# First token group's mix, residual and selection in two passes, tile 0 alone and then tile 1 with the samples

**Trace summary.** The page is one execution under the profiler, slowest core; times in us unless marked ns, Lnnn a source line. Parts: engine busy times, 40 slices in busy tenths (PEclk is TensorE's granted clock), DMA queues, the critical chain, the costliest instruction groups (busy, mean ns, idle before and its releaser), DMA issues.

```text
span 4632.5 us, 46600 instructions
## 1 busy us (share of the span) xinstructions
PE 3420.3 (74%) x16090; PEld 1698.3 (37%) x16090; DVE 2766.8 (60%) x6603; ACT 933.6 (20%) x2008; POOL 2399.4 (52%) x2391
## 2 busy tenths in 40 slices
PE   7989989778979889696989789798763333433455
PEld 4555755445535544253444345443320000000000
DVE  3443411789876754677776767554787667664420
ACT  3552210124522210012444423100110000000000
POOL 0000000134476646555777666565567777777775
PEclk9998999889989889898999999899875555555566
DMA  8774452577798999999999999899999999999998
GB/s 319 277 270 173 172 158 82 220 290 267 266 374 343 370 355 414 378 390 369 393 395 396 326 352 368 343 384 412 349 370 420 419 405 419 420 400 420 420 420 330
DMA packets 445320, 1580.59 MB, mean 341 GB/s; under 512 B 48328, under 2 KB 87624, under 8 KB 434720
## 3 DMA queue, kind: packets, MB, share of 16 engines
q0 software_dynamic: 342688, 1298.29, 71.6%
q1 hardware_dynamic: 100496, 277.67, 16.2%
q10 hardware_dynamic: 1904, 1.65, 0.1%
HBM read 1527.99 MB, written 49.43 MB: 341 GB/s over the span
## 4 chain that ended last, share of the span: by engine, by line
PE 41%; DMA 19%; DVE 18%; POOL 11%; issue 7%; ACT 3%; SPq 0%; DVEq 0%; ACTq 0%; POOLq 0%
DMA peer_v_ring<-in_peer_v,expertsT 11%; PE wide L1832 8%; POOL peer_v_ring L2429 6%; PE wide L2133 5%; PE bank L2486 5%; DVE peer_u_ring L2587 5%; DMA peer_u_ring<-in_peer_u,experts 5%; POOL peer_u_ring L2421 5%; PE wide L753 3%; PE wide L1404 3%; PE wide L1392 3%; PE wide L818 2%; PE bank L1832 2%; PE wide L763 1%; PE wide L828 1%
## 5 line engine op out<-in xcount | busy, mean ns | idle before, releaser
L2421 POOL DMA_INDIRECT peer_u_ring<-in_peer_u,experts x1089 | 1114.8, 1024 | 789.6 <-DVE peer_u_ring L2587 502.6
L2486 PE MATMUL bank<-peer_v_ring,peer_lone 128*32 128x512 f32 x4356 | 801.7, 811 | 822.3 <-DMA peer_v_ring<-in_peer_v,expertsT 745.0
L2429 POOL DMA_INDIRECT peer_v_ring<-in_peer_v,expertsT x1089 | 1105.6, 1015 | 444.9 <-issue 289.4
L2587 DVE SCALAR_TENSOR_TENSOR peer_u_ring<-peer_u_ring,wide 128x1024 f32<-128x1024 f32 x680 | 815.5, 1218 | 427.7 <-DMA peer_u_ring<-in_peer_u,experts 410.0
L2486 PEld LDWEIGHTS bank<-peer_v_ring,peer_lone 128*32 128x32 f32 x4356 | 108.7, 123 | 1368.0 <-issue 1330.9
L2587 DVE SCALAR_TENSOR_TENSOR peer_u_ring<-peer_u_ring,peer_h 128x1024 f32<-128x1024 f32 x409 | 490.9, 1219 | 25.7 <-SPq L274 16.2
L1404 PE MATMUL wide<-w_ring,hT 128*128 128x256 f32 x1152 | 268.8, 392 | 6.4 <-DVE gla_v L1729 6.4
L753 PE MATMUL wide<-hT,w_ring 128*128 128x384 f32 x768 | 269.2, 499 | 5.6 <-DVE sb_hide L2690 3.1
L2133 PE MATMUL wide<-mT,w_ring 128*128 128x384 f32 x768 | 268.7, 500 | 3.2 <-SPq L274 3.2
L2390 POOL MEMSET peer_lone<- 128x1087 f32 x1 | 1.0, 1004 | 496.5 <-SPq L274 496.5
L1404 PEld LDWEIGHTS wide<-w_ring,hT 128*128 128x128 f32 x1152 | 222.3, 196 | 69.1 <-issue 38.7
(11 more groups left out here) (313 smaller groups left out, 4922.5 us busy)
## 6 DMA issues: line engine op xcount, KB each, us to landing
w_ring<-in_weights SPq DMA_DIRECT2D x312, 512.0 KB, 6.6
sb_kc<-in_kcT POOLq DMA_DIRECT2D x16, 2048.0 KB, 8.5
sb_vc<-in_vc POOLq DMA_DIRECT2D x16, 2048.0 KB, 8.7
peer_u_ring<-in_peer_u,experts POOLq DMA_INDIRECT x1089
peer_v_ring<-in_peer_v,expertsT POOLq DMA_INDIRECT x1089
mod_w<-in_w_ada SPq DMA_DIRECT2D x15, 1024.0 KB, 11.0
mod_w_later<-in_w_ada SPq DMA_DIRECT2D x9, 1024.0 KB, 7.4
scores<-sel_sc SPq DMA_DIRECT2D x6, 1024.0 KB, 9.2
```

Of the source, the lines that this page charges most:

```text
L2421: pool.indirect_dma_start(buffer, None, K.A["peer_u"], bass.IndirectOffsetOnAxis(ap=K.ids_of[:, j % CHOSEN, k:k + 1], axis=0)).then_inc(lo ...
L2429: pool.indirect_dma_start(buffer, None, K.A["peer_v"], bass.IndirectOffsetOnAxis(ap=K.ids_of_turned[:, j % CHOSEN, t:t + 1], axis=0)).then ...
L2486: last = pe.matmul(self.F.psum[strip:strip + 32, :], self.lone[:, mark - at:mark - at + 32], self.buffer("v", m)[0][:, c * HALF:(c + 1) * ...
L2587: dve.scalar_tensor_tensor(u, u, 1.0, h2, ALU.mult, ALU.mult, accum_out=self.dots[:, j % 2, k:k + 1]).then_inc(self.dot_done, 1)
```

**Old kernel.**

| | before |
|---|---|
| time, median of 3 | 4629.01 us (4624.56 to 4632.31) |
| the profiled execution's own time | 4634.72 us |
| its span | 4632.5 us |
| TensorE busy | 3420.3 us (74%) |
| VectorE busy | 2766.8 us (60%) |
| GpSimd busy | 2399.4 us (52%) |
| ScalarE busy | 933.6 us (20%) |
| moved by DMA | 1580.59 MB, mean 341 GB/s |
| share of the 16 DMA engines of the fetches of experts (GpSimd's queue) | 71.6% |

**Computes.**

```python
h   = layer_norm(x) * (1 + scale1) + shift1
# from h @ w_in: gated linear attention (4 heads) -> oA, stick-breaking attention (16 heads x 64) -> oB, gates mg_a, mg_b
mix = (sigmoid(mg_a) * (oA @ w_gla_proj) + sigmoid(mg_b) * (oB @ w_sb_proj)) @ w_o
x   = layer_norm(ALPHA * x + gate1 * mix) * ln1_w + ln1_b
h2  = layer_norm(x) * (1 + scale2) + shift2
q   = (h2 @ peer_wq).reshape(n, 8, 2, 128)
s   = einsum('nhpd,hpkd->nhpk', q, peer_keys)            # 128 keys in each half
sc, ix = top_k(s, 16)                                    # of the 16 x 16 pairs the best 16 -> eid, g = softmax
act = gelu(einsum('nhkd,nd->nhk', peer_u[eid], h2))      # 128 experts for each token
f   = einsum('nhk,nhkd->nd', g * act, peer_v[eid])
y   = layer_norm(ALPHA * x + gate2 * f) * ln2_w + ln2_b
```

**Modification.** The three groups stay as they are for norm, stick and gla (now called fronts). For mix, res and select the first group is two (backs): tile 0 alone, then tile 1 with the samples, each with its own pass through the 56 weight chunks of these stages. No expert slot runs beside the first pass; 114 run beside the second. Slots 370 and 754 at the ends of the second and third group stay. Tile 1 is now chosen in the second pass's select instead of beside slots. Since the expert stage's buffers are live during the second pass, the first pass has buffers of its own for queries and keys, and the ring for the first 128 slots has 11 buffers instead of 14. The diff, cut to its core:

```diff
@@ -37,7 +37,7 @@
 LOG_EXP = "natural_log_exp_and_others"
 
 SBUF_FROM, SBUF_TO = 16512, 229375
-NU, NV = 7, 7
+NU, NV, FIRST_RING = 7, 7, 11
 BESIDE = (NU + NV + 8) * 4 * D + 4 * (31 + 2 * 16 * 32 + 32 + 1) + 5 * 4 * SLOTS + 3840
 
 CHUNKS = 3 * SB_PAIRS + 6 * GLA_HEADS + 4 * KC + 8 + 2 * PEER_HEADS
@@ -47,10 +47,13 @@
 MARGIN, AHEAD, CONSTS = 14, 6, 11
 CHOSEN = 4
 STAGES = ("norm", "stick", "gla", "mix", "res", "select")
+FRONT = 3
+BACK_CHUNKS = CHUNKS - MIX_AT
 
 
 @dataclass
 class Group:
+
 
 
     n: int
@@ -80,17 +85,33 @@
     def T(self):
         return P * self.nt
 
+    @property
+    def col0(self):
+        return P * self.first
+
 
 def grouped(spans):
-    out, first = [], 0
-    for n, (lo, hi, sample) in enumerate(spans):
-        out.append(Group(n, lo, hi, sample, first, P * first))
-        first += out[-1].nt
-    return out
-
-
-GROUPS = grouped(((0, 2, True), (2, 5, False), (5, 8, False)))
+
+
+    fronts, backs, stages, chunks = [], [], 0, 0
+    for (lo, hi, sample), parts in spans:
+        front = Group(len(fronts), lo, hi, sample, sum(g.nt for g in fronts), stages, chunks)
+        stages += FRONT
+        for lo, hi, sample in parts:
+            first = sum(g.nt for g in backs)
+            backs.append(Group(len(backs), lo, hi, sample, first, stages - FRONT, chunks, P * (first - front.first)))
+            stages += len(STAGES) - FRONT
+            chunks += BACK_CHUNKS
+        chunks += MIX_AT
+        fronts.append(front)
+    return fronts, backs, chunks
+
+
+GROUPS, BACKS, ALL_CHUNKS = grouped((((0, 2, True), ((0, 1, False), (1, 2, True))), ((2, 5, False), ((2, 5, False),)), ((5, 8, False), ((5, 8, False),))))
+RUNS = [(f, [b for b in BACKS if f.first <= b.first < f.first + f.nt]) for f in GROUPS]
 ORDER = [t for g in GROUPS for t in g.tiles]
+WEIGHTS = [c for _, backs in RUNS for c in (*range(MIX_AT), *(MIX_AT + c for _ in backs for c in range(BACK_CHUNKS)))]
+assert len(WEIGHTS) == ALL_CHUNKS
 
 
 class Arena:
@@ -238,11 +259,11 @@
         return Arena(self.nc, self.beside_at, self.beside_at + BESIDE)
 
     def stage(self, G, name):
-        return len(STAGES) * G.n + STAGES.index(name)
+        return G.stages + STAGES.index(name)
 
     def chunk(self, pe, G, c):
 
-        n = CHUNKS * G.n + c
+        n = G.chunks + c
         pe.wait_ge(self.w_in[n % self.NW], 16 * (n // self.NW + 1))
         return self.w_ring[:, n % self.NW, :]
 
@@ -252,12 +273,12 @@
 
     def feed(self, sp, G, c):
 
-        upto = min(CHUNKS * G.n + c + self.NW, CHUNKS * len(GROUPS))
+        upto = min(G.chunks + c + self.NW, ALL_CHUNKS)
         while self.fed < upto:
             n = self.fed
             if n >= self.NW:
                 sp.wait_ge(*self.w_freed[n - self.NW])
-            sp.dma_start(self.w_ring[:, n % self.NW, :], self.A["weights"][n % CHUNKS]).then_inc(self.w_in[n % self.NW], 16)
+            sp.dma_start(self.w_ring[:, n % self.NW, :], self.A["weights"][WEIGHTS[n]]).then_inc(self.w_in[n % self.NW], 16)
             self.fed += 1
 
     def start(self, e, G, name):
@@ -284,31 +305,27 @@
 
 
     units, marks, names = [], [], []
-    for g in GROUPS:
-        units += [10.0] * 2
-        names += ["norm"] * (len(units) - len(names))
+
+    def stage(name, more):
+        units.extend(more)
+        names.extend([name] * len(more))
+
+    for g, backs in RUNS:
+        stage("norm", [10.0] * 2)
         if g.sample:
-            units += [17.0] + [30.0] * SB_PAIRS
+            stage("stick", [17.0] + [30.0] * SB_PAIRS)
         else:
-            units += [2.0] * 4 + [2.2] * g.nt + [1.0] + [2.2 + 7.5 / g.hi] * (2 * (SB_PAIRS * g.hi + 1))
-        names += ["stick"] * (len(units) - len(names))
-        units += [4.0, 5.0, 4.0]
-        for _ in range(GLA_HEADS):
-            units += [3.0] * (2 * g.nt) + [3.0, 5.0, 3.0, 5.0] + [3.0, 2.0] * (g.nt - 2) + [2.0]
-        units += [6.0]
-        names += ["gla"] * (len(units) - len(names))
-        units += [2.6] * (2 * 4 * KC)
-        names += ["mix"] * (len(units) - len(names))
-        units += [2.7, 2.7, 2.7, 2.7, 2.0] * g.nt + [3.0] * 5
-        names += ["res"] * (len(units) - len(names))
-        units += [2.5] * (4 * PEER_HEADS) + [2.4] * 4
-        names += ["select"] * (len(units) - len(names))
-        marks.append(len(units))
-    chosen = 4 * PEER_HEADS + 4
-    out = [0] * (marks[0] - chosen) + [2 * max(0, n // 4 - 2) for n in range(chosen)]
+            stage("stick", [2.0] * 4 + [2.2] * g.nt + [1.0] + [2.2 + 7.5 / g.hi] * (2 * (SB_PAIRS * g.hi + 1)))
+        stage("gla", [4.0, 5.0, 4.0] + ([3.0] * (2 * g.nt) + [3.0, 5.0, 3.0, 5.0] + [3.0, 2.0] * (g.nt - 2) + [2.0]) * GLA_HEADS + [6.0])
+        for b in backs:
+            stage("mix", [2.6] * (2 * 4 * KC))
+            stage("res", [2.7, 2.7, 2.7, 2.7, 2.0] * b.nt + [3.0] * 5)
+            stage("select", [2.5] * (4 * PEER_HEADS) + [2.4] * 4)
+            marks.append(len(units))
+    out = [0] * marks[0]
     for n, here in enumerate(marks[:-1]):
         stop = marks[n + 1]
-        before, to = max(out[-1], SLOTS * GROUPS[n].first - MARGIN), SLOTS * GROUPS[n + 1].first - MARGIN
+        before, to = max(0, SLOTS * BACKS[n].first - MARGIN), SLOTS * BACKS[n + 1].first - MARGIN
         total, done = sum(units[here:stop]), 0.0
         for w in units[here:stop]:
             done += w
@@ -1829,7 +1846,7 @@
                 for k in range(KC):
                     if k % (KC // 2) == 0:
                         K.tick("PE", beside)
-                    last = pe.matmul(out[:, 0:G.T], w[:, k, :], x[:, k, 0:G.T], start=(k == 0), stop=(k == KC - 1))
+                    last = pe.matmul(out[:, 0:G.T], w[:, k, :], x[:, k, at:at + G.T], start=(k == 0), stop=(k == KC - 1))
                 last.then_inc(bank.full, 1)
                 K.release(bank)
         K.end(pe)
@@ -1887,8 +1904,8 @@
         self.x, self.x1, self.h2 = (room.sb("res_" + n, [P, 2, D]) for n in ("x", "x1", "h2"))
         self.small = room.sb("res_stats", [P, 2, 6]), room.sb("res_mv", [P, 2]), *(room.sb("res_" + n, [P, 1]) for n in "vyt")
         room = K.early()
-        self.mods.append(room.sb("res_mods_s", [P, 3, D]))
-        self.first_mods, self.first_ln1, self.first_x = room.sb("res_first_mods", [P, 3, D]), room.sb("res_first_ln1", [P, 2 * D]), room.sb("res_first_x", [P, 2, D])
+        self.mods.append(Arena(K.nc, room.at + 4 * D * FIRST_RING, room.at + 4 * D * (NU + NV)).sb("res_mods_s", [P, 3, D]))
+        self.first_mods, self.first_ln1, self.first_x = room.sb("res_first_mods", [P, 3, D]), room.sb("res_first_ln1", [P, 2 * D]), room.sb("res_first_x", [P, 1, D])
         self.mods_in, self.ln1_in = [sem(f"res_mods_in{n}") for n in range(2)], sem("res_ln1_in")
         self.x_in, self.stored = [sem(f"res_x_in{n}") for n in range(2)], [sem(f"res_stored{n}") for n in range(2)]
         self.summed, self.steps, self.x1_steps, self.h2_steps = (sem("res_" + n) for n in ("summed", "steps", "x1_steps", "h2_steps"))
@@ -2057,6 +2075,8 @@
         self.keysT = low.sb("sel_keysT", [P, 2 * PEER_HEADS, NKEYS])
         assert low.at <= K.mT_at
         self.sc = K.arena(K.stage_at).sb("sel_sc", [P, nt, 2 * PEER_HEADS, NKEYS])
+        alone = K.arena(K.stage_at + 4 * 2 * PEER_HEADS * NKEYS)
+        self.first_qs, self.first_keysT = alone.sb("sel_first_qs", [P, 2, P]), alone.sb("sel_first_keysT", [P, 2 * PEER_HEADS, NKEYS])
         self.const_in, self.chosen, self.exp_done, self.named = sem("sel_const_in"), sem("sel_chosen"), sem("sel_exp_done"), sem("sel_named")
         self.sc_out, self.sc_in = sem("sel_sc_out"), sem("sel_sc_in")
 
@@ -2088,15 +2108,22 @@
 
     def later(self, j):
 
-        return j - sum(g.first <= j for g in GROUPS)
+        return j - sum(g.first <= j for g in BACKS)
 
     def group(self, j):
-        return [g for g in GROUPS if g.first <= j][-1]
+        return [g for g in BACKS if g.first <= j][-1]
+
+    def qs_of(self, G):
+
+        return self.qs if G.n else self.first_qs
+
+    def keysT_of(self, G):
+        return self.keysT if G.n else self.first_keysT
 
     def sync(self, sp, G):
         K = self.K
         K.start(sp, G, "select")
-        sp.dma_start(self.keysT[:, :, :], K.A["keysT"]).then_inc(self.const_in, 16)
+        sp.dma_start(self.keysT_of(G)[:, :, :], K.A["keysT"]).then_inc(self.const_in, 16)
         if G.n == 0:
             sp.dma_start(self.sixteen[:, :], K.A["sixteen"]).then_inc(self.const_in, 16)
         for h in range(PEER_HEADS):
@@ -2106,7 +2133,8 @@
             sp.wait_ge(bank.kept, bank.at["s", G.n, n])
         for i in range(1, G.nt):
             sp.dma_start(K.scores[G.first + i], self.sc[:, i, :, :].rearrange("p h n -> p (h n)")).then_inc(self.sc_out, 16)
-        sp.wait_ge(self.sc_out, 16 * (self.later(G.first + G.nt - 1) + 1))
+        if G.nt > 1:
+            sp.wait_ge(self.sc_out, 16 * (self.later(G.first + G.nt - 1) + 1))
         K.end(sp)
 
     def tensor(self, pe, G, beside):
@@ -2267,19 +2295,16 @@
 
     def head_at(self, s):
```

(77 more changed lines are left out.)

**Effect.** The kernel now needs 1.1% more time.

| | before | after |
|---|---|---|
| time, median | 4623.48 us (4620.89 to 4632.31, 6 runs) | 4672.60 us (4669.98 to 4679.72, 6 runs) |
| ratio | 1 | 1.0106 (95% interval 1.0093 to 1.0119) |
| span of the profiled execution | 4632.5 us | 4673.8 us |
| TensorE busy | 3420.3 us | 3416.8 us |
| VectorE busy | 2766.8 us | 2770.5 us |

The kernel became 49 us slower, and TensorE and VectorE are busy as long as before; only the transfers grew, by 31 MB. So it is a matter of when the work is done. The next fence answers to the earlier trace rows: the changed kernel by stretch (length, busy us of PE, PEld, DVE, ACT and POOL, granted clock, DMA share, GB/s). The first three lines are mix, res and select of tile 0 alone, the next three those of tile 1 with the samples, the last the second group from its first transposes to those of the third.

A forecast was written before the change was run, and what follows sets the result against it. The prediction took the moment when the second group ends to set the time: a start about 145 us later, less about 110 us taken back, is +35 us, giving 4664 us, range 4612 to 4710 us.

The forecast's parts named there:

- TensorE's work hardly grows: Mix to selection: a weight chunk of 5.16 us at 384 columns becomes 1.78 us at 128 plus 3.65 us at 256.
- What is added is waiting: First group's two passes: the added time is waiting rather than TensorE work; together they take 500 us.
- The lengths of the passes: Mix, residual and selection: 65, 45 and 90 us for tile 0 alone, then about 120, 75 and 105 us.
- the later start of the second group: After the two passes of 500 us together, the second group starts about 145 us later than before.
- The term most off in the passes: Selection of the second pass, which carries 114 dot products: forecast at 105 us.
- what the second group gives back: Second group, 100 slots fewer: up to 122 us of VectorE and about as much transfer; about 110 us taken back.
- The way to a faster kernel that the forecast named: Passes overlap better, 455 us, and the second group gives back 125 us: 4604 us; chance of faster 0.26.

**Why the prediction was right.**

The main cause: the first group's mix, residual and selection are chains of dependent steps on all engines, and going through them a second time makes the second group start later by more than it saves. The kernel with the two passes alone, in which tile 1 is chosen where it was before and only 14 slots run beside the second pass, was slower by 1.43% (1.22 to 1.64%), some 66 us: its three stages took 84.2 us more and its second group 21.7 us less. What else the change moves brings back about 17 us of it. In steps, each a kernel that was run:

| kernel | ratio | first group's mix to select | second group |
|---|---|---|---|
| before | 1 | 368.9 us | 1143.2 us |
| two passes alone | 1.0143 | 453.1 us | 1121.5 us |
| and tile 1's experts chosen in the second pass | 1.0115 | 464.9 us | 1091.2 us |
| and 100 expert slots moved beside the second pass (the change) | 1.0106 | 508.7 us | 1046.1 us |

Point by point:

- "TensorE's work hardly grows" held. A weight chunk of 5.16 us at 384 columns becomes 1.79 us at 128 and 3.45 us at 256, 5.24 us together; the forecast had 5.43 us. By the Trainium skill, page "TensorE: Matmul & The Clock Gate", section "Wait — 56ns, not 53.3ns?", a matmul at the full clock costs about 2.5 ns beyond its columns; 16 records more a chunk would make that 0.04 us, an estimate. The trace shows 0.08 us, twice that and as small beside the chunk.
- "What is added is waiting" held. In the kernel with the passes alone, mix grew by 10 us (171.3 to 64.3 + 116.9), the residual by 24 us (72.6 to 38.9 + 57.4) and the selection by 51 us (125.0 to 84.1 + 91.5). TensorE's idle time in the three stages went from 54.7 to 123.3 us. The residual took 38.9 us for one tile, 57.4 for two and 72.6 for three, so some 20 us of it come once a pass whatever its tiles (an estimate from these three). The ranking of tile 0, eight heads at 8.7 us each, ran before while three tiles were scored and now holds up the first pass alone, and the second selection took 91.5 us though it ranked nothing, 12.4 us of them the landing of the keys.
- The lengths of the passes were forecast at 200 and 300 us and took 187.3 and 321.4 us; the later start of the second group was forecast at 145 us and was 141.3 us (984.7 to 1126.0). The term most off in the passes is the second selection, 132.4 us instead of 105: its ranking and the dot products beside it take turns on VectorE, which is busy for 116.1 us of it, and a head comes every 11.8 to 12.9 us instead of 8.7. With 100 slots fewer beside the pass it took 103.1 us.
- The step that failed in size, and in its reason, is what the second group gives back. The forecast took TensorE's 952 us there as given, let 75 of its 183 us idle stay, and so took back about 110 us for 100 dot products at 1.22 us of VectorE and as much transfer. The second group became 97.1 us shorter. TensorE's idle time went from 183.7 to 121.8 us, so 122 us stayed and not 75; and its busy time, taken as fixed, fell at the same 4176 records from 959.5 to 924.3 us, with the granted clock at 0.94 instead of 0.91 in the mean.
- Only 45 of the 97 us are the slots'. The 100 slots take none of TensorE's records out of the second group. They took 27 us of its idle time, as its waits for the values of experts fell from 59.4 to 26.9 us and the DMA share from 0.96 to 0.90, and 18 us of its busy time. Beyond that taking slots away no longer shortens its waits: with 80 more moved out to the third group the second was 49.7 us shorter, but 46.1 us of that were TensorE's own work on those slots, and its idle time stayed (121.8 and 118.2 us).
- 30 us came from the choosing of tile 1, which the forecast had priced in the second pass and had forgotten to take out of the second group; there VectorE's busy time in norm and stick fell from 309 to 247 us and the stretch from 370 to 339 us. The other 22 us appeared with the passes alone and stay unexplained. That the forecast's 110 us came near 97 us is luck: two of the three parts were not in it.
- The slots themselves, the most visible part of the change, are a wash: 44 us paid in the passes, 45 us returned in the second group. The Trainium skill, page "Perfetto Trace Analysis", section "Optimization Strategy", says that interleaving regimes with different busiest engines may help. Here moving slots from a stretch with the DMA share 0.96 beside passes with 0.59 gained nothing that could be measured: 29 of the 44 us were paid in the second selection, which hung on VectorE already, and 11 us in the second residual, where VectorE waited for fetches of experts that took up to 38 us to land.
- A rival that the forecast left out is the 29 MB of weights read a second time, on transfers that are near their full share later (a DMA share of 0.98 behind the second group, before and after). With seven eighths of that reading left out the kernel was still 0.60% (0.40 to 0.80%) slower than before; the passes were 14.8 us shorter, the second group the same, and 6.4 us of the rest lie ahead of the edit. So it accounts for 15 to 21 of the 49 us, through the passes and not through the stretches behind them.
- The way to a faster kernel that the forecast named, passes of 455 us with 125 us given back, did not come about: passes of 453 us were seen only without the slots and the ranking beside them, and then the second group gives back 22 us.

Open: the 22 us above (the profiled execution of the kernel before took 11 us more than its median, which may be a part of them), and how the 84 us of the passes alone divide among weights, ends of stages and the chains; the weights were cut only with the slots in place. That the passes alone are slower than the kernel before is clear of the noise; in the steps from 1.0143 to 1.0115 and on to 1.0106 neighbouring intervals overlap, so these rest on the stretches of single executions.

**What to carry to other kernels.**

Splitting stages by tokens cost the matmul engine little here (16 us of 314 with the passes alone) and the stages 84 us, since the serial chains in them come once more; count those chains before counting the bytes or the matmuls. Work moved out of a later stretch is worth there only what the engine that binds that stretch gets back: 100 slots with 1.22 us of VectorE each gave back 45 us, and cost 44 us where they went. So price both ends of a move by the engine that binds each end. Take one part of a change away at a time: the part that looked like the point of this one, slots beside the second pass, was worth nothing, and the side effect, a ranking that left a stretch where VectorE was busy for 309 of 370 us, was worth more, some 13 us by the medians and 18 us by the stretches.

**What the runs showed of the hardware.**

- A transfer's landing time depends on what stands ahead of it and beside it. The selection's table of 8 KB landed 12.2 us after its issue, behind the 1 MB of keys that took 12.1 us. The same keys were waited for 16.1 us in the second selection with 114 slots beside the pass, and 14.1 us with 14. With both loaded early these waits were gone, and waits of 4.7 and 6.5 us for weights took part of their place.
- The first group's three stages had a granted clock of 0.92 in the mean before and 0.83 with two passes, between the levels of 1.2 and 2.4 GHz: 0.95 in the first mix, where TensorE was busy for 59.8 of 64.3 us, and 0.68 in the first residual, where it was busy for 18.7 of 38.8 us. The Trainium skill, page "TensorE: Matmul & The Clock Gate", section "What's actually happening", has the throttled clock as the default that activity releases; the trace agrees. One tile's projection took 16.72 us for 32 records in that residual, against 15.68 us for 32 in the kernel before, so there this cost is about a microsecond.
